# The front chain of a two-block kernel: keys in two halves, three reorderings, six buffers for fetched rows

### What does this kernel compute?

```python
x = first_block(x, ...)          # in-projection, gated delta rule, attention, feed-forward
# second block, layer 0, text side
cn = _modulate(_rmsnorm(h_ctx, norm1_g[i]), csh1, csc1)
y_c = _chunk_mixer(cn, cm_w_in[k], cm_ln_g[k], cm_ln_b[k], cm_w_s[k], cm_b_s[k], cm_w_out[k])
h_ctx = h_ctx + cg1 * y_c
h_ctx = h_ctx + cg2 * _peer(_modulate(_rmsnorm(h_ctx, norm2_g[i]), csh2, csc2), ...)

def block(hb):                   # _peer, 8 heads, 128 keys in each half, 16384 experts
    q = (hb @ w_q).reshape(PEER_BLOCK, PEER_HEADS, 2, PEER_DHALF)
    s = jnp.einsum("nhkd,hkmd->nhkm", q, sub_keys)
    s_half, i_half = lax.top_k(s, PEER_TOPK)
    cand = s_half[:, :, 0, :, None] + s_half[:, :, 1, None, :]
    top_s, top_c = lax.top_k(cand.reshape(PEER_BLOCK, PEER_HEADS, PEER_TOPK * PEER_TOPK), PEER_TOPK)
    ...
    ids = k1 * PEER_KEYS + k2
    g = jax.nn.softmax(top_s, axis=-1)
    ue = jnp.take(u_tab, ids, axis=0)
    act = jax.nn.gelu(jnp.einsum("nd,nhkd->nhk", hb, ue))
    return jnp.einsum("nhk,nhkd->nd", (g * act), ve)
```

### Which lines change?

The keys, 2 MB, are loaded in two halves of 1 MB into two places. The first half is loaded early, behind the image x, which GpSimd's queue now loads; the second half is loaded where the whole was. The wait for keys moves from before the first query tile: the first half is waited for there, the second at head 4's scores. The first batch of lags and injection is turned inside the first mixer tile's `prepare`, where it stood before the mixer; VectorE does the first two modulation rows in the midst of its parameters, where they stood behind them. The scores of head h-1 come behind the first query tile of head h, where they came behind its fourth, and the first two heads' scores wait for the kept text (they now use banks 4 and 5). The image's norm, its split into parts and the first weight's split come ahead of the last head's choice on VectorE. The fetched rows get six buffers (`UBUFS`) in the places attention, merge, add, up, down and rest, and four in the others, taken in the order in which they come free.

```diff
-UBUFS, VBUFS = 4, 4
+UBUFS, VBUFS = 6, 4
...
+ROW_HOMES = {name: homes for names, homes in (
+    (("in", "misc", "inverse", "levels"), (14336, 15360)), (("recurrence",), (27648, 28672)), (("gated",), (18432, 19456)),
+    (("attention", "merge", "add"), (18432, 19456, 6144, 7168)), (("up", "down", "rest"), (14336, 15360, 16384, 17408)))
+    for name in names}
+def dot_buffers():
+
+    uses, last, out = [0] * UBUFS, [None] * UBUFS, []
+    for n in range(NFETCH):
+        ready = range(2 + len(ROW_HOMES[dot_place(n)]))
+        b = min(ready, key=lambda b: -1 if last[b] is None else last[b])
+        out.append((b, uses[b], last[b]))
+        uses[b], last[b] = uses[b] + 1, n
+    return out, uses
...
-                    b = n % UBUFS
-                    if n >= UBUFS:
-                        pool.wait_ge(sem("rows_used"), n - UBUFS + 1)
+                    b, _, last = UFETCH[n]
+                    if last is not None:
+                        pool.wait_ge(sem("rows_used"), last + 1)
...
-                        if place == "down":
-                            pool.wait_ge(sem("ffn_inner"), 1)
-                        if place == "rest":
-                            pool.wait_ge(sem("inputs_scaled"), 3 * KD_)
+                        if b >= 4:
+                            pool.wait_ge(sem("gdn_gated"), 1)
...
+            pool.dma_start(X[:, :, image], io["x"]).then_inc(sem("cols1_loaded"), 16)
+            pool.wait_ge(sem("cols1_loaded"), 16)
+            pool.wait_ge(sem("row_ready"), 3)
+            pool.dma_start(KTX[0], keys[:, 0:NH, :]).then_inc(sem("cols1_loaded"), 16)
+            pool.wait_ge(sem("cols1_loaded"), 32)
...
-            pool.dma_start(KTX.rearrange("p n d m -> p (n d m)"), io["keys"]).then_inc(sem("tables_loaded"), 16)
+            pool.dma_start(KTX[1], keys[:, NH:2 * NH, :]).then_inc(sem("tables_loaded"), 16)
...
-            load(X[:, :, 0:S], io["x"])
...
             def prepare(t):
 
+                if t == 0:
+                    turn_injection(0)
+                    sum_lags(0)
                 turn_lags(t)
...
-                pe.wait_ge(sem("modulation_operands"), 4)
-                turn_injection(0)
-                sum_lags(0)
                 l0, w0 = mixer(slice(S, 2 * S), WST, 80, 2, MRT[:, 0, :], prepare)
...
                     if h >= 2:
                         L.take("key_scores_used")
+                    else:
+                        pe.wait_ge(sem("text_kept"), 2)
+                    if h == 4:
+                        pe.wait_ge(sem("tables_loaded"), 96)
...
-                pe.wait_ge(sem("tables_loaded"), 96)
+                pe.wait_ge(sem("cols1_loaded"), 32)
                 for h in range(NH):
-                    linear(4, 8, HTX, S, part=None if h else lambda k: L.take("inputs_shifted"))
-                    if h:
-                        scores(h - 1)
-                    else:
+                    linear(4, 8, HTX, S, part=None if h else lambda k: L.take("inputs_shifted"),
+                           between=lambda t: scores(h - 1) if h and t == 0 else None)
+                    if h == 0:
...
-                for _ in parameters():
-                    pass
+                par = parameters()
+                for _ in range(4):
+                    next(par)
                 first_rows(0)
                 scaled(0, 0).then_inc(sem("modulation_operands"), 1)
+                for _ in par:
+                    pass
                 prepare_lags(0)
...
-                for h in range(NH):
-                    L.take("key_scores")
-                    choose(h, ...)
+                for h in range(NH - 1):
+                    choose_text(h)
...
             input_low(0)
             part_low("in", PLAIN, 0)
+            close_text()
```

More of the change, by code:

```diff
@@ L104, in pick_buffers @@
     return out
+ROW_HOMES = {name: homes for names, homes in (
[10 more added lines that the diff above has]
+    return out, uses
+UFETCH, UUSES = dot_buffers()
 def picks_until(j):
@@ L369, in build @@
         SQ1, SQ2, HTX = A(10240, 8, S), A(10240, 8, S), A(6144, 8, S)
[L370 to L375, removed]
+        QTX, WST = A(10240, 32, S), A(6144, D)
+        KTX = [H[:, :, 0:S], A(8192, NH, S)]
+        TLEFT, TCAND, TLEFT2 = A(28672, 4, P), A(29184, 2, 256), A(29696, 2, 256)
+        TSV, TIDX = A(30208, 2, 2, 16), A(30272, 2, 2, 16).bitcast(U32)
+        TIDF, TTC = A(30336, 2, 2, 16), A(30400, 2, 16).bitcast(U32)
+        TCI, TCF = A(30432, 2, 2, 16).bitcast(U32), A(30496, 2, 2, 16)
+        TOH, TKK, TTS = A(30720, 4, 16, 16), A(31744, 2, 256), A(32256, 16, 16)
         HTOK = [X[:, 4 * i:4 * i + 4, S:2 * S] for i in range(2)]
@@ L378, in build @@
         ROW_IDS, WEIGHTS, SHARES = H[:, 0, S:2 * S].bitcast(U32), H[:, 1, S:2 * S], H[:, 2, S:2 * S]
-        ROW_HOMES = {"in": 14336, "misc": 14336, "inverse": 14336, "levels": 14336, "recurrence": 27648, "gated": 18432,
-                     "attention": 18432, "merge": 18432, "add": 18432, "up": 14336, "down": 9728, "rest": 18432}
         def u_rows_at(n):
-            b = n % UBUFS
-            return stage[:, 0:D] if b == 0 else work[:, 3840:3840 + D] if b == 1 else A(ROW_HOMES[dot_place(n)] + D * (b - 2), D)
+            b = UFETCH[n][0]
+            return stage[:, 0:D] if b == 0 else work[:, 3840:3840 + D] if b == 1 else A(ROW_HOMES[dot_place(n)][b - 2], D)
         KEPT_BACK = A(0, 2, S)
@@ L543, in _ @@
             pool.wait_ge(sem("tables_loaded"), 48)
+            keys = io["keys"].rearrange("p (n x) -> p n x", n=2 * NH)
             pool.wait_ge(sem("row_ready"), 1)
@@ L559, in _ @@
             pool.wait_ge(sem("row_ids_made"), 1)
-            fetch_u(dots_until("misc") + UBUFS)
+            fetch_u(dots_until("misc") + 4)
             pool.wait_ge(sem("kk_evacuated"), 2)
@@ L564, in _ @@
             for lev in range(1, LEVELS - 2):
-                fetch_u(dots_until("inverse") + 2 * lev - 2 + UBUFS)
+                fetch_u(dots_until("inverse") + 2 * lev - 2 + 4)
                 pool.wait_ge(sem("upper_product"), lev)
@@ L575, in _ @@
             pool.dma_start(POS, io["pos"]).then_inc(sem("tables_loaded"), 16)
-            fetch_u(dots_until("down") + UBUFS)
+            fetch_u(dots_until("down") + 4)
             pool.wait_ge(sem("tables_loaded"), 128)
@@ L1007, in scores @@
                         L.take("key_scores_used")
+                    else:
+                        pe.wait_ge(sem("text_kept"), 2)
+                    if h == 4:
+                        pe.wait_ge(sem("tables_loaded"), 96)
                     for i in range(2):
                         for k in range(2):
+                            n = 2 * h + k
                             for d in range(2):
-                                last = mm(bank(2 + h % 2)[:, S * i + P * k:S * i + P * k + P],
-                                          QTX[:, 4 * h + 2 * k + d, P * i:P * i + P], KTX[:, 2 * h + k, d, :],
+                                last = mm(bank(4 + h % 2)[:, S * i + P * k:S * i + P * k + P],
+                                          QTX[:, 2 * n + d, P * i:P * i + P], KTX[n // NH][:, n % NH, P * d:P * d + P],
                                           start=(i == 0 and k == 0 and d == 0), stop=(d == 1), skip_group_check=True)
                     L.mark(last, "key_scores")
-                pe.wait_ge(sem("tables_loaded"), 96)
+                pe.wait_ge(sem("cols1_loaded"), 32)
                 for h in range(NH):
-                    linear(4, 8, HTX, S, part=None if h else lambda k: L.take("inputs_shifted"))
-                    if h:
-                        scores(h - 1)
-                    else:
+                    linear(4, 8, HTX, S, part=None if h else lambda k: L.take("inputs_shifted"),
+                           between=lambda t: scores(h - 1) if h and t == 0 else None)
+                    if h == 0:
                         L.take("rows_added")
@@ L1026, in text_chain @@
                         L.mark(last, "text_turned")
+                for k in range(KD_):
+                    sum_part(SQX0, k)
                 evacuated()
                 scores(NH - 1)
-                for _ in range(2):
-                    L.take("key_scores_used")
             pe.wait_ge(sem("inputs_loaded"), 32)
             text_chain()
[L1034 to L1039, removed]
+            pe.wait_ge(sem("cols1_loaded"), 48)
             def parted(tiles, seen):
@@ L1057, in _ @@
             parted(QT_, 0)
+            for _ in range(2):
+                L.take("key_scores_used")
             def strip(tiles, kt, rhs):
@@ L1109, in _ @@
             L.take("head_squares")
-            L.mark(row_sums(bank(2)[:, S:2 * S], SQ[:, 8:16, :], False), "head_sums")
+            L.mark(row_sums(bank(2)[:, S:2 * S], SQ[:, 8:16, :], False), "product_ready")
             misc = strip(8, 8, H)
@@ L1113, in _ @@
             L.take("head_rstd")
-            spread(1024, HV[:, 0, :], "heads_spread")
+            spread(1024, HV[:, 0, :], "product_ready")
```

(41 more changed lines are left out.)

### What did one profiled run look like?

How to read it: one execution, slowest core, us unless ns; L and a number is a source line. 1 busy time by engine, 2 the same in 40 slices (tenths; PEclk the granted TensorE clock), 3 DMA queues, 4 the chain that set the end, 5 groups by cost and what they waited for, 6 DMA issues and landing times.

```text
span 3597.2 us, 54618 instructions
## 1 busy us (share of the span) xinstructions
PE 3196.1 (89%) x19370; PEld 2736.8 (76%) x19370; DVE 2756.5 (77%) x4857; ACT 1286.4 (36%) x2039; POOL 844.3 (23%) x616
## 2 busy tenths in 40 slices
PE   4878789987899776879999999989899999999998
PEld 2557688965787455878888888877589788888887
DVE  7974997665795556898799999984849987777776
ACT  2320153010241112137444444433342664444443
POOL 0000021232433332000366667654101000000000
PEclk7988899998999898889999999999999999999999
DMA  6864274477888798412799999996454245555554
GB/s 217 269 203 171 86 234 166 152 293 250 283 303 320 273 365 291 141 53 91 275 364 371 367 376 376 380 346 154 155 193 148 65 145 191 190 190 190 192 188 151
DMA packets 246970, 824.26 MB, mean 229 GB/s; under 512 B 40705, under 2 KB 50961, under 8 KB 245537
## 3 DMA queue, kind: packets, MB, share of 16 engines
q1 hardware_dynamic: 136720, 492.26, 39.7%
q0 software_dynamic: 85776, 320.57, 25.0%
q10 hardware_dynamic: 24320, 9.37, 1.0%
HBM read 797.80 MB, written 23.27 MB: 228 GB/s over the span
## 4 chain that ended last, share of the span: by engine, by line
PE 47%; DVE 28%; DMA 17%; issue 5%; ACT 1%; POOL 1%; SPq 0%; DVEq 0%; ACTq 0%; POOLq 0%
PE psum L1369 12%; DMA arena<-in_v,arena 8%; PE psum L1355 6%; DVE arena L2401 5%; PE psum L769 4%; PE psum L1073 4%; PE psum L1474 3%; DMA ring<-in_w 3%; PE psum L1357 3%; DMA stage<-in_u_rows,H 3%; PE psum L1049 2%; DVE u_split L2988 2%; PE psum L1330 2%; DVE arena L2546 1%; DVE up_rows L2704 1%
## 5 line engine op out<-in xcount | busy, mean ns | idle before, releaser
L1369 PE MATMUL psum<-v_split,coef_split 128*128 128x512 f32 x2856 | 702.3, 395 | 58.3 <-DVE coef_split L3031 58.0
L1369 PEld LDWEIGHTS psum<-v_split,coef_split 128*128 128x128 f32 x2856 | 523.6, 189 | 169.9 <-DVE coef_split L3031 65.7
L600 POOL DMA_INDIRECT arena<-in_v,arena x256 | 440.0, 1719 | 290.7 <-DVE arena L2401 219.3
L2401 DVE SCALAR_TENSOR_TENSOR arena<-arena 128x1024 f32<-128x1024 f32 x254 | 324.9, 1279 | 55.1 <-DMA arena<-in_v,arena 54.1
L1352 PEld LDWEIGHTS psum<-input_split,u_split 128*128 128x128 f32 x2832 | 348.5, 188 | 10.4 <-DVE u_split L2988 0.2
L1352 PE MATMUL psum<-input_split,u_split 128*128 128x256 f32 x2832 | 350.1, 279 | 0.0
L1355 PE MATMUL psum<-input_split,u_split 128*128 128x512 f32 x912 | 321.5, 391 | 0.0
L769 PE MATMUL psum<-arena,ring 128*128 128x256 f32 x1296 | 289.6, 383 | 32.1 <-DMA arena<-in_keys 26.7
L2988 DVE TENSOR_TENSOR u_split<-ring,u_split 128x1024 fp32r<-128x1024 f32 x250 | 305.2, 1221 | 6.5 <-ACT u_split L1757 6.4
L1757 ACT ACTIVATE u_split<-ring 128x1024 fp32r<-128x1024 f32 x250 | 263.2, 1054 | 125.1 <-DMA ring<-in_u 92.6
L1757 ACT ACTIVATE v_split<-ring 128x1024 fp32r<-128x1024 f32 x238 | 252.2, 1060 | 150.3 <-PE psum L1369 95.9
(11 more groups left out here) (501 smaller groups left out, 5582.0 us busy)
## 6 DMA issues: line engine op xcount, KB each, us to landing
ring<-in_w SPq DMA_DIRECT2D x420, 512.0 KB, 4.7
ring<-in_u SPq DMA_DIRECT2D x256, 512.0 KB, 3.8
ring<-in_v SPq DMA_DIRECT2D x256, 512.0 KB, 3.6
scratch_inj<-arena ACTq DMA_DIRECT2D x16, 512.0 KB, 3.4
arena<-scratch_inj POOLq DMA_DIRECT2D x7, 1024.0 KB, 7.7
arena<-in_keys POOLq DMA_DIRECT2D x3, 2048.0 KB, 9.2
scratch_cm<-work POOLq DMA_DIRECT2D x8, 512.0 KB, 3.6
scratch_cm<-arena POOLq DMA_DIRECT2D x8, 512.0 KB, 4.3
```

The lines of the kernel that those rows point to most:

```text
L600: pool.indirect_dma_start(VROWS[b], None, v_rows, bass.IndirectOffsetOnAxis(ROW_IDS2[:, m:m + 1], 0))\
L1369: last = mm(bank(2 + 2 * i + f), CFR[:, b, c, P * i:P * i + P], parts[:, v, 512 * f:512 * f + 512], start=(first and c == 0 and v == 0), s ...
L2401: ins = stt(acc, VROWS[b], WEIGHTS2[:, m:m + 1], acc, ALU.mult, ALU.add)
```

### How long did it take before?

| | |
|---|---|
| median of three runs (lowest to highest) | 3596.21 us (3595.25 to 3603.02) |
| the profiled execution's own time, and its span | 3599.02 us, 3597.2 us |
| TensorE busy | 3196.1 us (89%) |
| VectorE busy | 2756.5 us (77%) |
| ScalarE busy, GpSimd busy | 1286.4 us (36%), 844.3 us (23%) |
| HBM read and written | 797.80 MB, 23.27 MB, 228 GB/s |
| idle of VectorE before the dots, put down to fetched rows | 63.3 us |

### What did the forecast say?

Three limits in turn: VectorE's lags to about 180 us, TensorE's 26.7 us wait for keys, then VectorE's late choices; in the down-projection, the fetch round trip. 3596 - 20 (front) - 22 (buffers) = 3554 us, range 3528 to 3578 us.

### Did it help?

Run time went down by 0.84%.

The change takes 3570.24 us (median of 4 runs, 3563.79 to 3582.2) against 3599.61 us for the kernel before in the same comparison: a ratio of 0.9916, 95% interval [0.9895, 0.9938]. In a second comparison on another occasion it took 3565.72 us (6 runs) against 3595.74 us, ratio 0.9919 [0.9903, 0.9936]. So it is faster by about 30 us, of the 42 forecast.

The account below looks back on a forecast made before the run.

Parts of the forecast that it names:

- 20 us from the front: Front chain: early keys, early first mixer tile, earlier scores and norm together save about 20 us.
- 22 us from the buffers: Six fetch buffers: 15 us back in the down-projection (1101 to 1205 us), about 7 us in attention and add.
- 19 us for the keys: Before the first query tile: with half the keys early, queries start at about 266 instead of 285 us.
- an earlier first mixer tile: Up to about 180 us: gains nothing, as VectorE's lags are solid work; early modulation rows idle VectorE 3 to 4 us.
- The 6 us of the first scores waiting for the kept text: Front: first scores now wait for the kept text, whose parking follows late loads; costs about 6 us.
- The 10 us for the seventh head's scores: Behind the queries: scores behind the next head's first tile start VectorE's seventh choice three tiles earlier, about 10 us.
- some 2 us were forecast: In-projection: with the norm ahead of the eighth choice, the first dots wait some 2 us for rows.
- 15 us were forecast: Down-projection, stretch 1101 to 1205 us: six buffers give 15 us back.
- six let it approach TensorE's own pace: Down-projection: four buffers give a dot per 2.1 us or so, on the chain; six approach TensorE's own pace.
- 7 us were forecast for attention and add: Attention and add: six buffers give about 7 us; the gated stage keeps four.
- the fear that six fetches slow each other: Rival: late choice and first fetches hold up the in-projection, six fetches slow each other and weights; 3606 us, slower 0.04.

### Why was the prediction right, and where its sum was not?

The forecast was 3554 us, faster, in a range from 3528 to 3578 us; 3570 us lies inside it, and the direction was right. Of the 42 us forecast 30 came. The main cause of the outcome is the six fetch buffers: added alone to the kernel before, they took it from 3595.74 to 3565.14 us (ratio 0.9918 [0.9897, 0.9939]), as much as the whole change. The changed front with four buffers took 3592.22 us (ratio 0.9991 [0.9976, 1.0005]). The forecast had split its sum nearly evenly, 20 us from the front and 22 us from the buffers. That the time came so near is in part luck: the front gave nothing, and the buffers gave 30.6 us, 9 us more than forecast. The front's own terms (19 us for the keys, less 3 to 4, less 6, plus 10, less 2) also add up to 17 or 18 us and not to 20.

**The front's 20 us failed on a step that was not looked at: the queue in which the early load stands.** The forecast counted what loading half the keys early removes, a wait of 26.7 us on TensorE, and that did go: the first query tile then waits 6.9 us, for its input. But that input came 20 us late, so the queries began at 285.7 us, as before, and not at 266. The forecast did not ask what the new load's own wait holds up. GpSimd works its queue in order. In front of the stores of the readout matrices it now waited for the third modulation row, 84.8 us, and for the keys to land, 9.7 us. The first store went at 126.0 instead of 81.4 us, VectorE ran out of buffers and idled 15.4 us on the chain. With the load moved behind the fourth store and nothing else altered, the idle fell to under 1 us, the queries began at 268.5 us, and the kernel took 3550.37 us beside 3565.72 us for the change. So the chain that the forecast drew was there, worth 14.8 us beside the kernel with six buffers alone (3565.14 us), and this queue hid it.

**That an earlier first mixer tile gains nothing, and costs 3 to 4 us, was right** up to its size: VectorE idled 4.7 us for the modulation rows (4.6 to 5.2 us in three further profiles), and its work on the lags set the pace as before.

**The 6 us of the first scores waiting for the kept text were the right size at the wrong place.** TensorE stood 5.2 us ahead of the third query tile, where ScalarE's copies of the queries waited for the last stores of the readout matrices (with the load moved, 4.0 us at the same place); the scores themselves waited almost nothing for the text. The forecast's reason was close behind: in the profile of the change ScalarE stood 2.9 us for the parking of the text just before those scores, so that without the 5.2 us they would have had to wait for it.

**The 10 us for the seventh head's scores came only in part.** Three tiles fewer stand ahead of each head's scores, but the scores no longer cover the evacuation between two heads: one head takes 16.34 us on TensorE (from one scores at 330.24 us to the next at 346.58 us) where it took 15.60 us (316.72 to 332.32 us). Over six heads that gives back 4.4 of the 10 us. The wait for the first fetched rows behind the late last choice is 4.8 us; some 2 us were forecast.

**The buffers' 22 us were sized too small in total and wrongly distributed.** They gained 30.6 us. In the down-projection, 15 us were forecast and 8 to 10 came (between the norms on either side of the feed-forward, 260.9 us before, 251.7 us with the buffers alone, 251.0 and 253.0 us in two profiles of the whole change). The step "six let it approach TensorE's own pace" came true in the middle of the stage: with the buffers alone TensorE was busy 62.3 of 65 us, after 62.2 of 70 us. What failed is that the stage would then end at that pace. It ends with the dots: TensorE still waits 7.8 us (7.2 us before) for the last tile's sum, to which VectorE comes only behind them. A round of four fetches and their dots had taken 8.8 us (one wait begins at 1117.44, the next at 1126.24 us), a dot per 2.2 us. A round of six takes 12.0 us (1130.83 and 1142.80 us), a dot per 2.0 us, since the median fetch now lands after 10.1 instead of 7.1 us. Meanwhile the DMA engines are full: the moved data rose from 366 GB/s, in bursts to 410 and more, to a flat 409 GB/s. So the fear that six fetches slow each other was true, but they moved more in the same time. The stages up to the feed-forward, where 7 us were forecast for attention and add, gave 9 to 12 us. The stage behind the down-projection, for which nothing was forecast, gave 8 to 12 us; there the mean rate rose from 317 to 332 GB/s over the stage. What in that stage let go is open: the changed front with four buffers in the new places was already 4.7 us faster there than before (202.6 against 207.3 us), but two profiles of the change differ by nearly as much (195.7 and 199.3 us). What lies behind it, some 2180 us, is the same to within what two profiles of the change differ by (2177 and 2186 us).

The Trainium skill, in "DMA: Bandwidth & Descriptors", section "Issuing engines are not separate DMA queues", says that transfers from all issuing engines run on the same 16 DMA engines and interleave. The trace agrees: fetches from GpSimd's queue and weights from SyncE's fill the 409 GB/s together, and the fetches' landing grows by 3 us as two more are in flight. In "HBM Reference", section "Specifications (TRN2)", it puts a core that streams alone at about 425 GB/s, bounded by its DMA engines; the 409 GB/s here, of 4 KB rows and 512 KB weight slots, stand near it. From that figure and the 366 GB/s of before one gets, as an estimate, that deeper fetching alone could shorten the middle of the down-projection by no more than 14% (1 - 366/425). By the measured ceiling it was 11% (1 - 366/409). From the stage's first fetch to the next norm it took 104.6 us before (1102.6 to 1207.2 us) and 94.1 us in the change (1097.0 to 1191.1 us), 10% less.

### What carries over to other kernels?

When a load is moved forward, ask first whose queue it goes into and what stands behind it there: an early load with a wait of its own delays every store and load behind it in an in-order queue, here by 45 us, and double buffers pass that on to the engine that fills them. Whether more buffers for a transfer on the critical chain still have room to pay is read from the rate in the stage's slices, not from its mean over the kernel: in the down-projection slices at the ceiling alternated with low ones, and two more buffers filled the gaps. Then ask what ends the stage: an engine that reaches its own pace in the middle may still wait at the end. Test the parts of a compound change alone; here one part made all of the gain and another part's flaw hid 15 us.

### What did the runs show of the hardware that had not been expected?

Gathers of 128 rows of 4 KB, beside contiguous weight loads, keep the DMA engines full: 409 GB/s together over 65 us, in slices between 386 and 426 GB/s, about two thirds of the engines' time on GpSimd's queue. The landing time of such a gather grew with the number in flight: 7.1 us in the median with four buffers (4.6 to 10.6 us), where the rate was 366 GB/s, and 10.1 us with six (5.4 to 11.3 us), where it was 409 GB/s.

A wait of TensorE cost more than its length. In the kernel before, TensorE once stood 4.49 us behind the dots in the down-projection; its granted clock in the 3.5 us behind that wait was 0.50 (1.2 GHz), and the next 44 products took 11.46 us, where 44 products took 9.66 us at a granted clock of 1.00 (2.4 GHz) with six buffers:

```profile
1168.50:1172.00 3.50, 3.45 (x8) 2.83 (x9) 2.78 (x5) 0.00 (x0) 1.43 (x3) 0.50 0.82 265
```
